# A layer's opening with rounded weight halves first, and its attention stage with two buffers for rounded keys and values

## The edit

In the opening GpSimd's coefficient operations become two ScalarE operations a part; the first reciprocal root is taken by ScalarE straight from the sums of squares; for parts 1 to 7 ScalarE rounds the first half of the weight part, then the block of x, then the second half; PE runs the eight hi*hi matmuls of a part before it waits for the lo parts. In the attention stage the rounded parts from the first dilated keys on turn through two buffers, and the third (`whi_f[2]`) takes weight slot 29 once the forgetting values are computed. Key and value halves are interleaved with branch projections, banks are reassigned, and ScalarE copies the dilated values out in place of VectorE.

```diff
-M_BRB1, M_BRB2, M_V12, M_V0, M_BRA, M_OUT, M_GU2 = 21, 22, 23, 25, 26, 27, 31
+M_BRB1, M_K12B, M_V12, M_BRB2, M_V12B, M_V0, M_BRA, M_OUT, M_GU2 = 20, 21, 22, 23, 24, 25, 26, 27, 31
...
-MORE_RAW = (27, 29, 30, 31, 38, 40) + tuple(range(42, 51))
+MORE_RAW = (27, 29, 30, 31, 32, 40) + tuple(range(42, 51))
...
-        raw_late = [raw_c, x_halves[0], raw_fox, raw_v, whi_f[0], whi_f[1]] + raw_h + [whi_f[2], x_halves[1]] + raw_a
+        raw_late = [raw_c, whi_f[2], x_halves[0], raw_fox, raw_v, whi_f[0]] + raw_h + [whi_f[1], x_halves[1]] + raw_a
...
-        v12_used = [(slot_used, N_FFN1 + M_V12 + 1 + i_) for i_ in range(2)]
-        free_late = [(scores_read, 1), (scores_ready, 4), (scores_read, 4), (pv_done, 4)] + v12_used + [h2_used] * 5 + [(pv_done, 6)] * 4
+        fvy_used, v12_used = (slot_used, N_FFN1 + M_FVY + 1), (slot_used, N_FFN1 + M_V12B + 1)
+        free_late = [(scores_read, 1), fvy_used, (scores_ready, 4), (scores_read, 4), (pv_done, 4), v12_used] + [h2_used] * 5 + [(pv_done, 6)] * 4
...
+        hi_index = {n_: i_ % HIS1 for i_, n_ in enumerate(HIS)}
+        for i_, m_ in enumerate(KV[KV.index(M_K0):]):
+            hi_index[N_FFN1 + m_] = i_ % 2
...
-        K0_BANKS = (0, 5)
+        K0_BANKS, V0_BANKS = (0, 1), (5, 1)
...
-            pool.wait_ge(gain_ready, 2)
-            for k in range(KC):
-                pool.wait_ge(scale_summed, k + 1)
-                pool.tensor_tensor(scale_a[:, 0, k:k + 1], mod[:, KC + k:KC + k + 1], cols[:, C_B + KC + k:C_B + KC + k + 1], ALU.add).then_inc(pro_added, 1)
-                pool.wait_ge(pro_added, k + 1)
-                pool.tensor_tensor(scale_a[:, 0, k:k + 1], scale_a[:, 0, k:k + 1], gain_1[:, k:k + 1], ALU.mult).then_inc(scale_ready, 1)
-                pool.wait_ge(pro_summed, k + 1)
-                pool.tensor_tensor(mod[:, k:k + 1], mod[:, k:k + 1], cols[:, C_B + k:C_B + k + 1], ALU.add).then_inc(pro_ready, 1)
+            pool.wait_ge(pro_summed, KC)
...
-            def lead_part(k):
-
+            def lead_scale(k):
+
+                act.wait_ge(scale_summed, k + 1)
+                act.activation(scale_a[:, 0, k:k + 1], mod[:, KC + k:KC + k + 1], ACT.Identity, scale=gain_1[:, k:k + 1],
+                               bias=cols[:, C_B + KC + k:C_B + KC + k + 1]).then_inc(scale_ready, 1)
+
+            def lead_shift(k):
+
+                act.wait_ge(pro_summed, k + 1)
+                act.activation(mod[:, k:k + 1], mod[:, k:k + 1], ACT.Identity, bias=cols[:, C_B + k:C_B + k + 1]).then_inc(pro_ready, 1)
+                act.wait_ge(pro_ready, k + 1)
+
+            act.wait_ge(gain_ready, 2)
+            act.wait_ge(eps_ready, 1)
+            act.wait_ge(ss_done, 1)
+            act.activation(first_norm[:, 2, :], banks[7][:, 0:TB], ACT.Abs_reciprocal_sqrt, scale=1.0 / D, bias=eps).then_inc(root_ready, 1)
+            lead_scale(0)
+            act.wait_ge(lead_landed[0], 16)
+            act.activation(lead_hi[:, 0, :], lead_raw[:, 0, :], ACT.Copy).then_inc(lead_rounded, 1)
+            lead_shift(0)
+            norm_hi(0, 0)
+            act.activation(tmpB[:, 0, :], banks[6][:, :], ACT.Copy).then_inc(rstd_copied, 1)
+            for k in range(1, KC):
+                lead_scale(k)
                 act.wait_ge(lead_landed[k], 16)
-                act.activation(lead_hi[:, k, :], lead_raw[:, k, :], ACT.Copy).then_inc(lead_rounded, 1)
-
-            root_of(0, first_norm[:, 2, :], first_norm[:, 0, :])
-            lead_part(0)
-            for k in range(KC):
-                act.wait_ge(pro_ready, k + 1)
+                act.activation(lead_hi[:, k, 0:T], lead_raw[:, k, 0:T], ACT.Copy).then_inc(lead_first, 1)
+                lead_shift(k)
                 norm_hi(0, k)
-                if k == 0:
-                    act.activation(tmpB[:, 0, :], banks[6][:, :], ACT.Copy).then_inc(rstd_copied, 1)
-                if k + 1 < KC:
-                    lead_part(k + 1)
+                act.activation(lead_hi[:, k, T:D], lead_raw[:, k, T:D], ACT.Copy).then_inc(lead_rounded, 1)
             hi(LEAD)
...
-            hi(slot(M_K12 + 1))
             evac_pt(0)
             evac_pt(1)
             exp_tile(2)
             exp_tile(3)
             evac_pt(2)
             evac_pt(3)
+            hi(slot(M_K12B))
             hi(slot(M_V12))
-            hi(slot(M_V12 + 1))
-            copy_y(M_K12 + 1, 5, T)
+            copy_y(M_K12B, 5, T)
+            hi(slot(M_V12B))
             hi(slot(M_V0))
+            act.wait_ge(slot_used, slot(M_V12B) + 1)
+            act.activation(v12[:, :], banks[0][:, :], ACT.Copy).then_inc(v_copied, 1)
             exp_tile(4)
+            act.wait_ge(v0_half, 1)
+            act.activation(v0[:, 0:2, :], banks[V0_BANKS[0]][:, 0:2 * GW].rearrange("p (b e) -> p b e", b=2), ACT.Copy).then_inc(v_copied, 1)
             exp_tile(5)
             evac_pt(4)
+            act.wait_ge(slot_used, slot(M_V0) + 1)
+            act.activation(v0[:, 2, :], banks[V0_BANKS[1]][:, 0:GW], ACT.Copy).then_inc(v_copied, 1)
             evac_pt(5)
...
-            variance(0, first_norm[:, 0, :], banks[7][:, 0:TB])
-            rstd_m2(0, *(first_norm[:, j, :] for j in (1, 2, 3, 0)), ready=rstd_ready)
+            dve.wait_ge(root_ready, 1)
+            root, work = first_norm[:, 2, :], first_norm[:, 3, :]
+            step(dve.tensor_tensor(work, root, root, ALU.mult))
+            step(dve.scalar_tensor_tensor(out=work, in0=banks[7][:, 0:TB], scalar=D * EPS, in1=work, op0=ALU.add, op1=ALU.mult))
+            dve.scalar_tensor_tensor(out=first_norm[:, 1, :], in0=work, scalar=-3.0 * D, in1=root, op0=ALU.add, op1=ALU.mult).then_inc(rstd_ready, 1)
             pro_sum(0, 0)
...
             lo(slot(M_K12))
-            lo(slot(M_K12 + 1))
+            shift_sum(0)
+            shift_sum(1)
             y_evac(0)
             dve.wait_ge(slot_used, slot(M_K0) + 1)
             for f in range(2):
                 dve.tensor_scalar(k0[:, f, :], banks[K0_BANKS[f]][:, 0:NEAR], 0.125, None, ALU.mult).then_inc(kv_evac, 1)
+            lo(slot(M_K12B))
             lo(slot(M_V12))
-            shift_sum(0)
-            shift_sum(1)
-            lo(slot(M_V12 + 1))
+            shift_sum(2)
+            shift_sum(3)
+            lo(slot(M_V12B))
             dve.wait_ge(turned, 3)
             dve.tensor_scalar(k12[:, :, :], banks[1][:, :].rearrange("p (f t) -> p f t", f=4), 0.125, None, ALU.mult).then_inc(t_used, 1)
             lo(slot(M_V0))
-            shift_sum(2)
             bias_tile(4)
-            shift_sum(3)
-            dve.wait_ge(slot_used, slot(M_V12 + 1) + 1)
-            dve.tensor_copy(v12[:, :], banks[5][:, :]).then_inc(kv_evac, 1)
+            shift_sum(4)
             normalise(4)
             bias_tile(5)
-            shift_sum(4)
+            shift_sum(5)
             normalise(5)
-            shift_sum(5)
             shift_sum(6)
-            dve.wait_ge(v0_half, 1)
-            dve.tensor_copy(v0[:, 0:2, :], banks[0][:, 0:2 * GW].rearrange("p (b e) -> p b e", b=2)).then_inc(kv_evac, 1)
             shift_sum(7)
             dve.wait_ge(sig_ready, 2)
             dve.tensor_tensor(tmpA[:, 1, :], banks[2][:, :], sig[:, 1, :], ALU.mult).then_inc(forget_gated, 1)
-            dve.wait_ge(slot_used, slot(M_V0) + 1)
-            dve.tensor_copy(v0[:, 2, :], banks[1][:, 0:GW]).then_inc(kv_evac, 1)
...
+                pe.wait_ge(lead_first, k)
+                pe.wait_ge(h_hi_ready, k + 1)
+                for n in range(LEAD):
+                    if n == 2:
+                        pe.wait_ge(lead_rounded, k + 1)
+                    for f in range(2):
+                        pe.matmul(gate_up_bank(n, f), w(n, k * 256 + f * P, P)[0], h1[:, 0, k, :], start=False, stop=False)
                 pe.wait_ge(lead_split, k + 1)
                 pe.wait_ge(h_ready, k + 1)
                 for n in range(LEAD):
-                    last = gate_up(n, k)
+                    for f in range(2):
+                        pe.matmul(gate_up_bank(n, f), w(n, k * 256 + f * P, P)[0], h1[:, 1, k, :], start=False, stop=False)
+                        last = pe.matmul(gate_up_bank(n, f), w(n, k * 256 + f * P, P)[1], h1[:, 0, k, :], start=False, stop=k == KC - 1)
...
+            pe.wait_ge(t_used, 2)
             pe.wait_ge(kv_evac, 10)
             keys_0(range(0, 4))
             values(0)
@@ -1535,24 +1561,24 @@
             values(2)
             values(3)
             keys_0(range(6, KC))
-            pe.wait_ge(kv_evac, 12)
-            first_block(M_K12, 0)
-            first_block(M_K12, 1)
+            first_block(M_K12, 5, 0)
             pe.wait_ge(y_ready, 1)
             pe.wait_ge(scores_read, 3)
             own(M_BRB1, 2, y_own, (2, 3), D, 2, 5)
+            first_block(M_K12B, 5, 1)
+            pe.wait_ge(kv_evac, 12)
+            first_block(M_V12, 0, 0)
             turn_copied(2, 4)
             own(M_BRB2, 2, y_own, (4, 5), D, 2, 5)
-            first_block(M_V12, 0)
+            first_block(M_V12B, 0, 1)
             scores(4)
```

(55 more changed lines are left out.)

## What the kernel has to compute

```python
mod = silu(c) @ ada_w + ada_b                         # nine vectors of 1024
h = modulate(rms_norm(x, norm_ffn1), sh1, sc1)        # h * (1 + scale) + shift
x = x + 0.5 * gt1 * swiglu(h, w_gate1, w_up1, w_down1)
h = modulate(rms_norm(x, norm_mix), sh2, sc2)
x = x + gt2 * hybrid_mixer(h, ...)                    # dilated attention (3 groups) + forgetting attention
h = modulate(rms_norm(x, norm_ffn2), sh3, sc3)
x = x + 0.5 * gt3 * swiglu(h, w_gate2, w_up2, w_down2)
return rms_norm(x, norm_final)
```

## The kernel as it stood

| what | value |
|---|---|
| median of 3 runs (lowest to highest) | 593.03 us (592.28 to 593.12) |
| profiled execution, its own time | 593.66 us |
| its span on the slowest core | 591.9 us |
| busy, PE / VectorE / ScalarE / GpSimd | 573.4 / 312.2 / 167.9 / 72.6 us |
| 28 to 66 us: PE | 38.00 us busy in 168 matmuls |
| PE's wait ahead of part 1 of the opening | 1.3 us |
| 28 to 66 us: VectorE, ScalarE | 33.43, 16.57 us busy |
| 445 to 480 us: PE busy, transfers | 33.88 us of 35, 267 GB/s |
| 540 to 560 us: PE busy, transfers | 20.00 us of 20, 345 GB/s |
| 560 to 592 us: PE busy, transfers | 23.44 us of 32, 225 GB/s |

### Its profile

One profiled execution on the slowest core, in us unless ns is written; L12 is line 12 of the kernel. 1 busy time (PEld: TensorE's weight loads), 2 busy tenths in 40 slices (PEclk: granted clock), 3 DMA queues, 4 the chain that ended last, 5 costly groups with the idle time before them and its releaser, 6 DMA issues.

```text
span 591.9 us, 7374 instructions; the slowest of 8 cores (589.2 to 591.9 us)
## 1 busy us (share of the span) xinstructions
PE 573.4 (97%) x3090; PEld 447.7 (76%) x3090; DVE 312.2 (53%) x466; ACT 167.9 (28%) x206; POOL 72.6 (12%) x115
## 2 busy tenths in 40 slices
PE   5899999999999999999999999999999999999994
PEld 3688888888888888888888889996678868643453
DVE  3899766556565366475454236454335778340111
ACT  5434432232322142143122214224034342120011
POOL 0123011111111011111100000005960000000000
PEclk9999999999999999999999999999999999999998
DMA  7999367757757657666652229478999779999992
GB/s 215 325 326 335 99 208 228 228 192 230 241 180 233 208 193 231 216 209 235 224 185 104 92 87 307 156 252 274 321 325 320 255 239 322 341 340 345 345 324 106
DMA packets 26914, 141.97 MB, mean 240 GB/s; under 512 B 3153, under 2 KB 3537, under 8 KB 16770
## 3 DMA queue, kind: packets, MB, share of 16 engines
q1 hardware_dynamic: 18818, 112.14, 58.5%
q0 software_dynamic: 8064, 29.36, 14.5%
HBM read 141.23 MB, written 0.26 MB: 239 GB/s over the span
## 4 chain that ended last, share of the span: by engine, by line
PE 87%; DMA 9%; DVE 2%; SPq 1%; ACT 0%; issue 0%; DVEq 0%; ACTq 0%
PE bank L1144 24%; PE bank L1145 24%; PE bank L1146 24%; PE bank L1285 8%; DMA rawy<-in_w_stream 6%; DMA lead<-in_w_stream 3%; PE bank L1299 2%; PE bank L1473 1%; PE bank L1393 1%; PE bank L1361 1%; PE bank L1322 1%; DVE h L739 1%; PE bank L1372 0%; DVE tmpA L732 0%; PE bank L1490 0%
## 5 line engine op out<-in xcount | busy, mean ns | idle before, releaser
L1144 PE MATMUL bank<-h,whi_lo 128*128 128x512 f32 (+2 forms) x336 | 127.1, 378 | 0.1
L1145 PE MATMUL bank<-h,whi_lo 128*128 128x512 f32 (+2 forms) x336 | 126.5, 376 | 0.0
L1146 PE MATMUL bank<-h,raw_lo 128*128 128x512 f32 x288 | 112.0, 389 | 0.0
L744 DVE SCALAR_TENSOR_TENSOR ada_ring<-ada_ring,c_row 128x1024 f32<-128x1024 f32 x56 | 67.8, 1222 | 74.7 <-DMA ada_ring<-in_ada_t 74.7
L699 DVE TENSOR_TENSOR raw_lo<-raw,whi_lo 128x2048 fp32r<-128x2048 f32 (+1 forms) x32 | 71.1, 2224 | 56.7 <-ACT whi_lo L488 56.7
L488 ACT ACTIVATE whi_lo<-raw 128x2048 fp32r<-128x2048 f32 (+1 forms) x32 | 59.5, 1859 | 105.5 <-DMA raw<-in_w_stream 102.1
L1144 PE MATMUL bank<-hid,whi_lo 128*128 128x512 f32 (+1 forms) x220 | 76.4, 347 | 0.0
L1145 PE MATMUL bank<-hid,whi_lo 128*128 128x512 f32 (+1 forms) x220 | 76.2, 347 | 0.0
L1146 PE MATMUL bank<-hid,raw_lo 128*128 128x512 f32 (+1 forms) x220 | 76.2, 347 | 0.0
L1144 PEld LDWEIGHTS bank<-h,whi_lo 128*128 128x128 f32 x336 | 63.2, 188 | 12.6 <-issue 1.1
L1145 PEld LDWEIGHTS bank<-h,whi_lo 128*128 128x128 f32 x336 | 63.2, 188 | 11.2
(11 more groups left out here) (296 smaller groups left out, 757.2 us busy)
## 6 DMA issues: line engine op xcount, KB each, us to landing
raw<-in_w_stream SPq DMA_DIRECT2D x41, 1024.0 KB, 8.0
ada_ring<-in_ada_t POOLq DMA_DIRECT2D x56, 512.0 KB, 5.6
rawz<-in_w_stream SPq DMA_DIRECT2D x8, 1024.0 KB, 10.8
rawy<-in_w_stream SPq DMA_DIRECT2D x8, 1024.0 KB, 12.0
ada_pro<-in_ada_t SPq DMA_DIRECT2D x7, 1024.0 KB, 13.5
rawx<-in_w_stream SPq DMA_DIRECT2D x7, 1024.0 KB, 9.6
lead<-in_w_stream SPq DMA_DIRECT2D x8, 512.0 KB, 14.1
whi<-in_w_stream SPq DMA_DIRECT2D x4, 1024.0 KB, 19.2
```

The costliest lines, as they stand in the source:

```text
L744: return dve.scalar_tensor_tensor(out=w_, in0=w_, scalar=1.0, in1=c_row[:, :], op0=ALU.mult, op1=ALU.mult, accum_out=mod[:, at:at + 1])
L1144: pe.matmul(out_, a[0], b[0], start=first, stop=False)
L1145: pe.matmul(out_, a[0], b[1], start=False, stop=False)
L1146: return pe.matmul(out_, a[1], b[0], start=False, stop=last)
```

## On the chip

The kernel needs nearly the same time, 0.47% more.

The changed kernel took 595.91 us (median of 6 runs, 595.23 to 597.96) against 593.08 us before (6 runs on the same chip): 1.0047 times as long, 95% interval 1.003 to 1.0064. It is slower by 2.8 us. In all that follows a ratio leaves out executions in which a die ran at a lower granted clock, while medians of the experiments hold all executions; where the two differ, the ratio counts.

What follows compares the result with a forecast made beforehand. The prediction took the opening to end at the pace of its slowest engine, VectorE in place of PE, and the late part to be bound by saturated transfers: 593.0 + 4.0 - 3.4 = 593.6 us, range 591.0 to 596.0.

Steps and rivals of the forecast that it cites:

- The opening would lose 4.0 us: Opening: VectorE's turn grows to about 6.3 us and takes over from PE; the end moves from 66.1 to 70.1 us.
- The shorter chain from the sums of squares to the norm: Before the opening: the shorter rstd chain ends behind the weights' landing at 24.84 us; no gain counted.
- A half rounding costs about 0.6 us: Opening, ScalarE: half of 1.06 us plus overhead, part of the 2.1 us before VectorE's weight subtraction starts.
- Attention and the end would give back 3.4 us, at most 4.5: Attention stage and end: bank wait gone and less transfer queue at the end, together 3.4 us, at most 4.5.
- PE's 1.1 us wait for the bank: Attention: first keys no longer wait for the bank of the dilated keys, 1.1 us.
- waits of 1.8 and 1.6 us for the last weights: End, transfers saturated from 480 us: one 1 MB load starts near 460 us, 3.1 us less queue at the end.
- the chances: Whole kernel against before: faster 0.22, within 0.2% 0.42, slower 0.36.
- The +4.0: Opening's term in the sum: a loss of 4.0 us.
- the -3.4: Term of attention and the end in the sum: a gain of 3.4 us.

## Looking back

### Why the time rose, and where the prediction was right and wrong

The changed kernel took 595.9 us, 2.8 more than before. The main cause: ScalarE rounds the second half of a weight part after the block of x, and VectorE, whose subtraction needs that half, stands 1.37 us in each of seven parts. VectorE's part grew from 5.18 to 6.22 us. PE's part needs 5.43, so VectorE replaced PE as the slowest, and the opening, from its first matmul on the first four weight slots to the first matmul on the slot after them, grew from 44.4 to 48.2 us. Moving the one instruction back ahead of the block, with all else of the change kept, made it 43.6 us and the kernel 591.1 us instead of 595.9 (0.9956 of the time before instead of 1.0047). With the opening of the change alone the kernel took 1.006 times the time before; with its attention stage alone 0.9974 times.

Point by point:

- *The opening would lose 4.0 us because VectorE's turn of a part grows to about 6.3 us, past PE's 5.43.* Right in mechanism, and 0.8 us too large: the turn was 6.22, and the opening's end came 3.2 us later on the median core (68.9 against 65.7). Forecast were 28.9 to 66.5 us for six turns, 6.27 each, so 0.3 us lies in the turn. Another 0.5 us is a start that came earlier (20.7 against 21.2), on which the forecast counted nothing.
- *The shorter chain from the sums of squares to the norm would change nothing, since the next weights land later.* Nearly right, for another reason. From the matmuls that sum the squares to the opening's first matmul it took 5.16 us before (on seven of eight cores) and 5.04 in the change (on five), so the chain gave 0.1 of those 0.5 us. The rest lies ahead of it: the sums began at 15.6 instead of 16.05 us on the median core. The change also lets ScalarE activate the conditioning vector without waiting for a small constant from VectorE (at 2.70 instead of 5.07 us on core 4), and PE's first matmul began at 4.5 to 5.1 us instead of 5.9 to 6.3. That this is what moved the start was not tried by itself.
- *A half rounding costs about 0.6 us.* Right: 0.61 us. By the Trainium skill, "ScalarE: Activation LUTs", section "What ACT_TABLE_LOAD costs", an activation with immediate operands takes 186 ns and 0.833 ns for each element, 612 ns for 512, and neighbours overlap by about 93 ns. The trace agrees: 0.61 to 0.62 us, and 0.52 to 0.53 from one start to the next. So splitting one rounding in two costs ScalarE little; it is the place of the second half that cost.
- *Attention and the end would give back 3.4 us, at most 4.5: PE's 1.1 us wait for the bank that the first and the dilated keys share, and its waits of 1.8 and 1.6 us for the last weights.* This is the step that failed, in its size. Alone, the new attention stage gained 1.5 us. The three waits sum to 4.5, and which of them was discounted to reach 3.4 was not said. Two of the terms were mis-sized. First, the waits for the last weights were read from one core, the slowest, which had the most: on the others they sum to 0.6 to 2.3 us, and PE can't gain back more than it waits. The transfers did run at 341 to 345 GB/s from 500 to 570 us, but not to the end: from 580 us on it was 54 GB/s. The stretch to the end fell by 1.9 us on the median core (49.6 to 47.6). Second, the 1.1 us for the bank did go, but the attention stretch, from the first copy of the forgetting queries to the first copy of the second network's hidden values, gained nothing on the median core (111.1 us both times), as new waits came: up to 1.2 us for the attention outputs and 1.3 us for the low part of the second key half.
- *Not foreseen: where those new waits come from.* The change puts two of VectorE's sums over weight slot 31 ahead of the copies that PE waits for. At the same time slot 29 enters the stream ahead of slot 31. From issue to landing slot 31 took 8.8 us before and 13.0 us after on core 5, and VectorE stood 8.37 us of that. On core 7 of the same execution it took 10.5 us and VectorE stood 5.91 us. The attention stretch was 112.35 us on core 5 and 109.88 on core 7, on each of the eight cores 104.0 us plus VectorE's wait. The Trainium skill, "DMA: Bandwidth & Descriptors", section "Queues, rings and completion order", says that each transfer engine takes its descriptors in ring order. The landing that is 4.2 us longer agrees with one more megabyte ahead of it, which at the 276 GB/s of that window is 3.8 us (an estimate). With the sums alone put later the stretch took 109.7 us on every core, so their place is what turns a late landing into a loss. That slot 29 makes slot 31 late was not tried by itself.
- *A term that was not in the sum: cores that start late.* In the profiled execution of the change the slowest core was one whose last quarter of x landed late: ScalarE stood 3.48 us for it, PE 3.4 us, and its opening began at 25.4 us instead of 20.7. Over all executions counted, the slowest core's span lies 2.2 us above the median core's in the change (594.1 against 591.9), 1.5 to 1.8 in the kernel before. It is 2.6 with the new opening alone and 1.45 with the new attention stage alone, so the surplus goes with the opening. Why is open. The loads of x were issued at the same time in both kernels; the slowest of them took 12.3 us to land in the change and 10.9 before, in the one execution of each that was profiled.
- *The sum and the chances.* 593.6 was forecast and 595.9 measured, so the range of 591 to 596 held by 0.1 us only, by its width and not by the sum: a rise of 0.6 us was forecast, and 2.8 came. Within 0.2% was held the likeliest, and slower by 0.5% came. The +4.0 stood nearly as it was, the -3.4 did not.

What stays open: the two halves sum to 2.1 us (+3.6 and -1.5), and 2.8 were measured for both. The 0.7 us between is within the intervals. On the median core the halves (+3.3 and -0.95) leave no such rest against the 2.1 us measured for both, so it lies in how late the slowest core starts, if it is not noise.

### What to carry to other kernels

When an operation is split so that its first half can start something early, put the second half where its engine stood idle before, not behind the next urgent task: another engine may need the whole. Before a fill task is moved forward on an in-order engine, ask when its data lands, since a wait there blocks everything behind it. And a wait that is to be won back is read on all cores, not on the slowest alone.

### What the runs showed of the hardware that was not expected

A late load at the start costs more than its wait. Windows of the changed kernel's core 6, which stood 3.4 us for x: busy time of each engine, then the granted clock, the transfers' share and GB/s.

```profile
10.00:20.00 10.00, 6.23 (x20) 4.33 (x20) 5.26 (x8) 4.28 (x8) 0.00 (x0) 0.76 0.99 308
20.00:30.00 10.00, 10.00 (x38) 8.38 (x38) 7.13 (x13) 4.97 (x11) 0.00 (x0) 0.73 0.97 312
```

On core 1 of the kernel before both stretches show 1.00. PE stood still on core 6 from 13.0 to 16.4 us, and means of 0.76 and 0.73 say that TensorE ran part of both stretches at the lower of its two levels, 1.2 instead of 2.4 GHz: the small matmuls that spread the norm over the partitions took 1.91 us (1.16 on core 7, at a granted clock of 1.00). From the matmuls that sum the squares to the opening's first this core took 7.46 us, five others 5.04. So a wait of 3.4 us moved the opening of this core to 25.4 us, 4.7 behind the median core, and 2.4 of that came after the wait. Two late cores of other kernels with this opening (waits of 2.2 and 3.1 us, first lead matmul at 25.3 and 25.6 us) show 0.90 and 0.76, and 0.76 and 0.73, in the same two stretches.
